# Expert matrices asked for by two DMA queues instead of one

## The diff under test

From pair 6 on, the matrices with odd numbers in the order of a pair (first up, second up, second down) are asked for by ScalarE on its own queue, between its computations; SyncE keeps the even ones (both gates, first down). In pair 6 ScalarE asks for the second down alone; in pair 14 ScalarE asks for all three, the two ups already while pair 13 is computed. Pair 15 stays with SyncE. ScalarE has no wait of its own on the slots: each request stands behind a wait that comes after the slot's emptying in TensorE's order. The second down is asked for once the hidden values of the first expert have been turned (TensorE does that after half of the second gate), the first up of the next pair once those of the second expert have been turned (after half of the first down), the second up of the next pair after the second down is done and copied.

```diff
-            def experts_whole(q, s, u, odd):
-                for n, (w, p) in enumerate(MATRICES):
+            def experts_whole(q, s, u, odd, mine=(0, 2, 4)):
+                for n in mine:
+                    w, p = MATRICES[n]
                     i, _ = place(odd, n, 1)
...
-            with sp.Fori(WHOLE, PAIRS // 2 - 1) as t:
+            experts_whole(2 * WHOLE, 2 * WHOLE, WHOLE, 0, (0, 1, 2, 3, 4))
+            experts_whole(2 * WHOLE + 1, 2 * WHOLE + 1, WHOLE, 1)
+            with sp.Fori(WHOLE + 1, PAIRS // 2 - 1) as t:
                 for odd in range(2):
                     experts_whole(2 * t + odd, 2 * t + odd, t, odd)
...
-        def rounds(eng, step, closing, next_round=None, whole=None):
+        def rounds(eng, step, closing, next_round=None, whole=None, fifteenth=None):
...
-            later = whole or step
+            later = fifteenth or whole or step
...
-            def step(r, q, s, u, odd, first=False, last=False):
+            def load(n, q, odd):
+                w, p = MATRICES[n]
+                i, _ = place(odd, n, 1)
+                act.dma_start(whole_slot(i), w[bass.ds(2 * q + p, 1), :, :].rearrange("a p f -> p (a f)")).then_inc(slot_in[i], 16)
+
+            def step(r, q, s, u, odd, first=False, last=False, fill=()):
...
                 gated(0)
+                if 5 in fill:
+                    load(5, q, odd)
                 act.wait_ge(S["wpickT_done"], s + 1)
                 copy(gT, psY.rearrange("p (a t) -> p a t", a=2)[:, :, 0:TOK]).then_inc(S["gT_ready"], 1)
...
                 gated(1)
+                if 1 in fill:
+                    load(1, q + 1, 1 - odd)
...
                 act.wait_ge(S["down_done"], 2 * s + 2)
                 copy(ye[0][CAP:P], psT[CAP:P]).then_inc(S["ye_ready"], 1)
+                if 3 in fill:
+                    load(3, q + 1, 1 - odd)
...
-            rounds(act, step, closing)
+            rounds(act, step, closing, None, functools.partial(step, fill=(1, 3, 5)), functools.partial(step, fill=(5,)))
```

More of the change, by code:

```diff
@@ L359, in __call__ @@
                 self.eng.wait_ge(self.s, self.base + self.n)
+        MATRICES = ((A["w_gate"], 0), (A["w_up"], 0), (A["w_gate"], 1), (A["w_up"], 1), (A["w_down"], 0), (A["w_down"], 1))
         @block.sync
@@ L415, in _ @@
             fill("w_o", 1, ("sk_ps", 4))
-            MATRICES = ((A["w_gate"], 0), (A["w_up"], 0), (A["w_gate"], 1), (A["w_up"], 1), (A["w_down"], 0), (A["w_down"], 1))
             last_front = [("wo_ps", 4), ("wo_ps", 8)] + [("sv_ps", n + 1) for n in range(4)] + [("sv_ps", 4), ("o_out", XH)]
```

## The program it belongs to

```python
def moe(h, w_router, b_router, w_gate, b_gate, w_up, b_up, w_down, b_down):
    ...
    logits = (t @ w_router + b_router).astype(jnp.float32)
    top_v, top_i = lax.top_k(logits, TOP_K)          # TOP_K = 4 of N_EXPERTS = 32
    probs = jax.nn.softmax(top_v, axis=-1)
    comb = jnp.sum(jax.nn.one_hot(top_i, N_EXPERTS, dtype=jnp.float32) * probs[..., None], axis=1)
    y = jnp.zeros((B * T, D), jnp.float32)
    for e in range(N_EXPERTS):
        gate = jnp.minimum(t @ w_gate[e] + b_gate[e], SWIGLU_LIMIT)
        up = jnp.clip(t @ w_up[e] + b_up[e], -SWIGLU_LIMIT, SWIGLU_LIMIT)
        hid = (up + 1.0) * gate * jax.nn.sigmoid(gate * SWIGLU_ALPHA)
        y = y + comb[:, e:e + 1] * (hid @ w_down[e] + b_down[e]).astype(jnp.float32)
    return y.astype(h.dtype).reshape(B, T, D)
```

## The kernel as it stood

| what | value |
|---|---|
| median of 3 runs | 1313.71 us (1312.81 to 1316.04) |
| profiled execution: its time, its span | 1313.26 us, 1311.5 us |
| TensorE matmul busy | 1267.5 us (97%) |
| ScalarE busy | 192.2 us (15%) |
| moved by the hardware queues of the engines | 459.53 MB, 83.8% of 16 engines' span |
| chain that ended last | PE 72%, DMA 24%, DVE 2%, ACT 1% |

### One profiled run, no edit

How to read it: one execution, slowest core, us unless ns; L and a number is a source line. 1 busy time by engine, 2 the same in 40 slices (tenths; PEclk the granted TensorE clock), 3 DMA queues, 4 the chain that set the end, 5 groups by cost and what they waited for, 6 DMA issues and landing times.

```text
span 1311.5 us, 18801 instructions
## 1 busy us (share of the span) xinstructions
PE 1267.5 (97%) x8194; PEld 628.4 (48%) x8194; DVE 413.5 (32%) x834; ACT 192.2 (15%) x352; POOL 16.8 (1%) x38
## 2 busy tenths in 40 slices
PE   9999999999999999999998999999999999999996
PEld 7778856677773443434433342433333342443432
DVE  4987746433122212122121212112121311212122
ACT  4114323212121010000100000010000000010102
POOL 0002000000000000000000000000000000000000
PEclk9999999999999999999999999999999999999998
DMA  9334041495969999999999999999999999999994
GB/s 319 129 116 128 4 161 56 172 380 229 402 278 428 428 428 427 428 427 429 427 430 433 431 430 430 431 432 432 432 432 432 432 432 432 432 432 431 427 427 178
DMA packets 32655, 464.34 MB, mean 354 GB/s; under 512 B 7680, under 2 KB 9280, under 8 KB 11344
## 3 DMA queue, kind: packets, MB, share of 16 engines
q1 hardware_dynamic: 31760, 459.53, 83.8%
q0 software_dynamic: 832, 3.90, 0.8%
HBM read 458.34 MB, written 5.07 MB: 353 GB/s over the span
## 4 chain that ended last, share of the span: by engine, by line
PE 72%; DMA 24%; DVE 2%; ACT 1%; issue 0%; SPq 0%; DVEq 0%
PE ps L1159 36%; PE ps L601 25%; DMA ring<-in_w_down 11%; DMA arena<-in_w_down 10%; PE ps L1183 4%; DMA ring<-in_w_gate 3%; PE ps L1227 2%; PE ps L1188 1%; PE ps L1170 1%; PE ps L1176 1%; DVE ring L1550 0%; DMA ring<-in_w_in 0%; PE ps L1217 0%; PE ps L1264 0%; PE ps L1229 0%
## 5 line engine op out<-in xcount | busy, mean ns | idle before, releaser
L1159 PE MATMUL ps<-ring,xT 128*64 128x512 f32 x1536 | 343.5, 599 | 5.7 <-DMA ring<-in_w_gate 4.0
L601 PE MATMUL ps<-arena,ring 128*128 128x288 f32 (+3 forms) x1136 | 226.9, 367 | 1.0 <-DMA ring<-in_w_in 1.0
L1159 PEld LDWEIGHTS ps<-ring,xT 128*64 128x64 f32 x1536 | 107.2, 138 | 232.7 <-issue 217.1
L601 PEld LDWEIGHTS ps<-arena,ring 128*128 128x128 f32 (+1 forms) x1136 | 176.5, 176 | 46.6 <-issue 4.2
L1159 PE MATMUL ps<-ring,arena 128*64 128x512 f32 x768 | 171.7, 596 | 6.7 <-DMA ring<-in_w_down 6.7
L1306 ACT ACTIVATE arena<-ps 128x512 f32<-128x512 f32 (+5 forms) x136 | 76.5, 570 | 595.2 <-PE ps L1176 335.4
L1159 PE MATMUL ps<-arena,xT 128*64 128x512 f32 x512 | 114.4, 594 | 0.0
L1159 PEld LDWEIGHTS ps<-ring,arena 128*64 128x64 f32 x768 | 53.1, 137 | 107.4 <-issue 95.7
L2007 DVE TENSOR_SCALAR xT<-ps 128x512 f32<-128x512 f32 x32 | 22.1, 692 | 178.3 <-PE ps L1159 178.3
L1962 DVE TENSOR_TENSOR xT<-ps,vec 128x1024 f32<-128x1024 f32 x15 | 18.4, 1225 | 178.0 <-PE ps L1188 178.0
L1159 PE MATMUL ps<-arena 128*64 128x512 f32 x256 | 61.4, 624 | 12.8 <-DMA arena<-in_w_down 12.8
(11 more groups left out here) (221 smaller groups left out, 780.0 us busy)
## 6 DMA issues: line engine op xcount, KB each, us to landing
ring<-in_w_up SPq DMA_DIRECT2D x18, 4096.0 KB, 30.1
ring<-in_w_up SPq DMA_DIRECT2D x28, 2048.0 KB, 23.5
ring<-in_w_down SPq DMA_DIRECT2D x14, 4096.0 KB, 29.1
ring<-in_w_down SPq DMA_DIRECT2D x19, 2048.0 KB, 21.6
ring<-in_w_gate SPq DMA_DIRECT2D x9, 4096.0 KB, 30.8
arena<-in_w_gate SPq DMA_DIRECT2D x9, 4096.0 KB, 29.3
ring<-in_w_gate SPq DMA_DIRECT2D x14, 2048.0 KB, 24.1
arena<-in_w_gate SPq DMA_DIRECT2D x14, 2048.0 KB, 25.1
```

Source lines behind the costliest of these rows:

```text
L601: return nc.tensor.matmul(out, lhsT, rhs, start=start, stop=stop)
L1159: last = nc.tensor.matmul(out[AT[h ^ swap], :], lhs(k), part(weights(i), 0, 4, D)[:, k % 4, h * 512:(h + 1) * 512], start=(fresh and k == ...
```

## Forecast, written ahead of the run

From the seventh pair on it took full transfer engines to bind, TensorE almost as full. A 1 us gain from rate against 1 to 2 us lost to order at the end gave no change, 1314 us, between 1305 and 1323 us.

## On the chip

About level: a run takes 0.43% more time than it did.

The changed kernel took 1320.15 us in the median of 13 runs (1316.78 to 1324.31), the kernel before 1314.0 us in 13 runs beside them. The ratio is 1.0043 (95% interval 1.0034 to 1.0051): slower by 0.43%, 5.6 us; the two medians lie 6.2 us apart. The profiled execution took 1317.23 us, with a span of 1315.3 us. It is one of the faster of the 13, and 4.0 us longer than the profiled one before (1313.26 us).

The account below looks back on a forecast made before the run.

Parts of the forecast that it names:

- the upper end, 1323 us: Strongest way to end slower: second down matrix of the fifteenth pair lands a matrix time late, 1313.7 + 9.7 us.
- the transfers' rate binds and doesn't rise: From the seventh pair on, transfer engines are full at 430 to 433 GB/s; a second queue leaves bytes per second unchanged.
- 1 us hoped for: Gain counted on from a higher transfer rate over the 54 whole matrices, out of 5 us if it rose 1%.
- asking some microseconds later doesn't matter: ScalarE's later requests, behind its own waits, should not let the transfer engines run dry; no cost given.
- three matrices are under way: Whenever TensorE waits for a matrix, three are under way, about 29 us of transfers.
- the order costs 1 to 2 us at the end: At the end, the first needed of two sharing matrices lands up to 9.7 us later; loss put at 1 to 2 us.
- the middle makes the order up: In the middle, later landing of the first needed matrix is made up, since transfers bind; no loss there.
- the last down load: Place of the end loss: asked for at 1261.0 us, lands 27.5 us later, TensorE follows at once; 1 to 2 us.
- The last step of the sum: Loss from order at the kernel's end, put at 1 to 2 us, against 1 us of gain from rate.

## Looking back

### Why the prediction held in its range and missed the size

The forecast was no change, 1314 us, within 1305 to 1323 us. The measured 1320.15 us lies inside, but it is slower by 0.43%, which the forecast had given a chance of 0.32, and no change within 0.3% one of 0.43. That it lies inside is in part luck: the upper end, 1323 us, was worked out for another path, the second down matrix of the fifteenth pair (pair 14, counted from 0) landing a whole matrix time late. In the trace of the changed kernel TensorE didn't wait for that matrix at all; its product started at 1242.74 us, right behind the one before it.

**The main cause.** Two queues share the transfer engines, so matrices are no longer complete in the order of their use. TensorE gets the matrix that it needs next later, and in the last pairs it has no idle time in which to regain that. In the trace of the changed kernel the first down product of pair 13 started 4.6 us later than in the kernel before (1169.94 against 1165.38 us); neither waited for a matrix after that except the old kernel, 0.34 us at its last one, and the last product started 4.0 us later, at 1292.66 instead of 1288.66 us. With the second queue used for pairs 7 to 10 alone (and the second down of pair 6) the kernel took 1314.14 us, ratio 1.0005 (0.9994 to 1.0015); with it used for pairs 11 to 14 alone (and the second down of pair 10) 1318.34 us, ratio 1.0031 (1.0019 to 1.0043). The same number of matrices, the same switch from one queue to two: only sharing near the end costs clear of noise.

A part of the late loss is the clock's. In the profile of the run with pairs 11 to 14 alone, the last wait for a matrix, 2.59 us, was followed by a product of 9.92 instead of 7.09 us at a mean granted clock of 0.70, 2.8 us that nothing behind it gave back. In the profiled execution of the changed kernel such a fall came one pair earlier and was regained. The median of the changed kernel lies 2.9 us above that profiled execution; whether a fall of the clock after the last wait makes up these 2.9 us, no trace shows.

**That the transfers' rate binds and doesn't rise: right.** It was argued that bytes per second stay what they are, with 1 us hoped for. A pair took 58.3 us with one queue and with two. The rate was 430 to 435 GB/s, and 430 to 433 GB/s before, but for one slice soon after the switch. From 880 to 1163 us the two queues of the changed kernel moved the same amount:

```profile
q1 hardware_dynamic: 2096, 61.34, 50.3%
q10 hardware_dynamic: 2095, 60.79, 49.9%
```

(packets, MB, share of the 16 engines' time). Together they fill the engines, and each gets half; the hoped for 1 us wasn't there. The Trainium skill says this much in "DMA: Bandwidth & Descriptors", section "Issuing engines are not separate DMA queues": requests from different engines run on the same 16 DMA engines and interleave. The trace agrees, with 2096 packets of the one queue and 2095 of the other.

**That asking some microseconds later doesn't matter: right in the steady part, wrong at the switch.** It was argued that ScalarE asks some microseconds later but that three matrices are under way whenever TensorE waits for one, so that the engines don't run dry. With one queue, and its requests for the first up and second down held back to the event behind which ScalarE asks for them (the turning of the hidden values), the kernel took 1313.86 us, ratio 0.9999. With two queues and ScalarE asking as soon as the slot was empty it was still slow, 1319.2 us, ratio 1.0039. So the lateness of the requests is not the main cause. But the statement that three matrices are under way failed once. ScalarE's first request, the second down of pair 6 at 742.52 us, had its queue to itself, and up to 766 us that queue took 41% of the engines' time. The first down, which was needed first, had been asked for at 726.13 us and stood in SyncE's queue. TensorE waited 11.24 us for that one, until 765.86 us. ScalarE's next request stands behind the turning that follows half of that product, so it came at 772.07 us, from ScalarE's timeline:

```profile
771.91 0.60 ACT L1310 ACTIVATE arena<-ps 128x512 f32<-128x512 f32 x1 [22.89 <-PE ps L1180]
772.07 0.34 ACTq L1503 DMA_DIRECT2D ring<-in_w_up  x1
```

Meanwhile one matrix, the next gate, was all that the engines had once both downs were in. From 745 to 1163 us they moved 0.66 MB less than before, 1.5 us. Between 693 us and the first down product of pair 13 the profiled execution fell back by 5.5 us (4.6 and the 0.95 us by which it had been ahead); by these bytes some 1.5 us of that are the dry moment and some 4 us the order. The split is an estimate from one execution of each kernel, and no run isolates it. Where the second queue was used for pairs 7 to 10 alone, the wait at the switch was 8.82 us, the engines moved 0.28 MB less, 0.6 us, and the kernel lost 0.05%, with an interval from -0.06% to 0.15%: the switch alone costs 2.0 us at most.

**That the order costs 1 to 2 us at the end: the term that was mis-sized.** It measured 4.6 us at the first down product of pair 13 and 4.0 us at the last product. The mechanism was named rightly: the first needed of two matrices that share lands up to one matrix time, 9.7 us, later, the middle makes it up, and the end need not. Its size was guessed as a small part of that, and it was looked for in the wrong place, at the last down load, for which TensorE of the changed kernel didn't wait any more; the lag came from the shared matrices of pair 13 and was carried on from there. An estimate of its size from the landings goes as follows. On each queue a matrix lands every 19.4 us on the mean (two matrix times), if each queue has half of the engines. In pair 13 the second up landed at 1163.0 us and the first down at 1168.3 us, so when the up was complete, (19.4 - 5.3) / 19.4 = 73% of the down, 7.1 us of transfers, had been moved ahead of it; when the down was complete, 27% of the second down, 2.7 us, had. TensorE of the kernel before waited 2.7 us between the up product and the down product, so a late up matrix is felt less by that: the lag is 7.1 - 2.7 = 4.4 us. The traces have 4.6 us at the first down product, and 0.95 us by which this execution was ahead, less the 1.5 us of the dry moment, if all of it reached this product: 4.0 us. The last step of the sum should have been: which matrix lands how late, less the wait that stands ahead of the next one, carried to the end in full.

**That the middle makes the order up, since transfers bind there.** Right in its effect but not in its course: TensorE doesn't regain the lag while the sharing goes on, since every pair's matrices land late by the same amount. It keeps the same pace, 58.3 us for a pair, at a later phase. It regains the lag only when a single queue follows for some pairs while transfers still bind: with the second queue given up after pair 10 it waited for no matrix between 986.76 and 1105.78 us, and was then where the kernel before had been.

### What to carry to other kernels

Here the transfer engines were full, and a second queue added no bandwidth (430 to 435 GB/s with it, 430 to 433 without); it took away the order. Where that is so, keep transfers that are used one after the other in one queue, above all the last ones before a stretch in which the consumer has no idle time, and price a sharing by how much of the later matrix is moved before the earlier one is complete, less the wait that the consumer already had there. A constant phase lag is invisible in the pace of the steady part; compare when the same product starts in both traces, and look for the last wait: what was late there was late at the end, by 4.6 and 4.0 us here.

### What the runs showed of the hardware

In the wait of 11.24 us at the first down matrix of pair 6 TensorE's granted clock fell to half. The stretches of its timeline around it (window, its length, busy time and instructions of PE, PEld, DVE, ACT and POOL, then the granted clock, the DMA share and GB/s):

```profile
760.00:765.80 5.80, 0.00 (x0) 0.00 (x0) 0.00 (x0) 0.00 (x0) 0.00 (x0) 0.50 1.02 441
765.80:771.20 5.40, 5.34 (x16) 1.50 (x16) 0.00 (x0) 0.00 (x0) 0.00 (x0) 0.66 1.01 437
771.20:790.00 18.80, 18.80 (x116) 9.47 (x116) 2.11 (x4) 2.37 (x4) 0.00 (x0) 1.00 0.96 398
```

The granted clock was 0.50 in the wait, the lower of its two levels, 1.2 GHz, 0.66 on the mean of the next 16 matmuls and 1.00 after them. These 16 took 5.43 us instead of 3.65 us. At this place nothing of it shows at the end: with the second queue used for pairs 7 to 10 alone the same 16 took 5.10 us, and the kernel lost nothing clear of noise. Behind the last wait it stays. With the second queue used for pairs 11 to 14 alone, TensorE's last wait for a matrix was 2.59 us, the product behind it took 9.92 instead of 7.09 us at a mean granted clock of 0.70, and the clock was back at 1.00 in the next products.
